# Experts' loop of a conformer/attention/MoE block: which engine evicts y, and where the first weight split stands

## The chip, the cores and the metric

One NeuronCore of a Trainium2 chip. The metric is the device time of one execution in microseconds, lower is better. All times below are of this one core.

## The reference

A transformer-like block over 1024 tokens of width 1024: a depthwise convolution branch, neighbourhood attention, a merge, and then a mixture of experts. The change lies in the last part, which is, cut down:

```
scores = sigmoid(hf @ w_router);  idx = top 8 of 64 experts (grouped);  wts = normalised scores * 2.5
slots: each expert's tokens padded to blocks of 128; slot_tok, slot_w, block_expert
for each block: xb = h_pad[tok]                                   # 128 x 1024
    y = (silu(xb @ w_gate[e]) * (xb @ w_up[e])) @ w_down[e]       # 256 wide inside
    yb = y * w[:, None]
routed = segment_sum(yb, slot_tok);  out = x + routed + shared
```

All is float32. Experts have 1024 x 256 gate and up matrices and a 256 x 1024 down matrix, 1 MB each.

## The kernel before, in words

Every engine has its own in-order program; semaphores tie them together. The experts' part is a loop over blocks of 128 slots, in every engine's program as `body(b, u)`, written out for four bodies (u = 0 to 3) and repeated by a loop over the count of blocks, which is known only at run time. A float32 product is made of three products of a rounded "hi" part and a "lo" rest, so each new expert's weights are split: ScalarE copies raw weights to `w_hi` (gate and up, four pieces of 128x1024, `split_hi`, L472) and to `dn_hi` (down, two pieces, `dn_split_hi`, L485), and VectorE subtracts to make `w_lo` (`split_lo`, L478) and `dn_lo` (`dn_split_lo`, L491). `first_block` does a split only where block b's expert is another than the block's before it, by a branch at run time. Experts have one or more blocks.

In body b the engines do this:

- TensorE: `down` of block b into banks ps4 and ps5 (L450), `turn_h` (L437, two transposes of block b+1's hidden rows), `turn_x` (L417, eight transposes of block b+3's tokens), `gate_up` of block b+2 (L430, 24 matmuls).
- ScalarE: `silu_act` for block b+1 (L612), one piece of w_hi for block b+3, the first half of y (L1287), `copy_hT` (L592), `copy_xT_act` (L586), the other three pieces of w_hi, the two pieces of dn_hi for block b+2. Where u = 0 it first reads three block-to-expert entries from memory.
- VectorE: `weigh` for block b+1 (L733), `next_rows` (L713), one piece of w_lo, the naming of the scatter rows (L1566), the second half of y (L1567), `copy_hT_lo` (L725), `copy_xT_dve` (L719), three pieces of w_lo, two of dn_lo.
- GpSimd: a gather of tokens for block b+5, and two scatters that add the halves of y into the result. The scatter of each half waits for the same half's scatter of the body before.
- SyncE: in order, for each expert, waits until the w_lo of the expert two back is done (its buffer is then free), loads gate and up (L297), waits for the last use of an older down buffer, loads down (L301), and waits for the gate/up load to land (L307) before it goes on.

`turn_h` waits for `weigh` (`hs_ready`), so a late VectorE holds TensorE there. `down` waits for both halves of the previous y (`y_evA`, `y_evD`). Raw gate/up weights have two buffers, w_hi and w_lo too.

```
        def split_hi(act, b, e, pieces):
            act.wait_ge(s["gu_here"], e + 1)
...
        def split_lo(dve, b, e, pieces):
            for j in pieces:
                dve.wait_ge(s["w_hi_ready"], PIECES * e + (1 + j))
```

Of the kernel before, what the change touches and what calls it, by code (L numbers as in the profile page):

```python
# [47 lines left out]
PIECES = 4  # L48
# [12 lines left out]
ACT = mybir.ActivationFunctionType  # L61
# [13 lines left out]
def build(nc, x, w_in, w_conv_out, w_attn_out, w_o, w_router, w_gate, w_up, w_down,  # L75
          w_sh_gate, w_sh_up, w_sh_down, mix_g, ffn_g, router_bias, bias_mid, bias_edge, small, consts, out):
    with ExitStack() as ctx:
# [19 lines left out]
        def parts(name, at, cols):  # L97
# [91 lines left out]
        y_sb = [slot_mem[:, 0:D], wring[:, 3 * D:4 * D]]  # L189
# [18 lines left out]
        ps = [ctx.enter_context(nc.psum_tensor(f"ps{i}", [P, 512], F32)) for i in range(8)]  # L208
# [10 lines left out]
            sh_done shs_ready shh_ready shT_done shT_ev shd_done acc_ready  # L219
            rt_step sel_ready sum_ready cum_done blk_done tab_ready  # L220
            tail_ready idx_ready pair_ready pair_done tok_w_out xg_in0 xg_in1 xg_in2 xg_in3 xT_done xT_hi xT_lo gu_done silu_ready hs_ready
            dn_hi_ready dn_lo_ready hsT_done hsT_hi_ready hsT_lo_ready y_done y_evA y_evD y_outA y_outD to_ready gl0 gl1 dl0 dl1 dl2 dl3 gu_here dn_here w_hi_ready w_lo_ready acc_first acc_out weight_ready""".split()}

        w_in_k = w_in.rearrange("(k p) n -> p k n", p=P)
        co_k = w_conv_out.rearrange("(k p) n -> p k n", p=P)
# [214 lines left out]
        def down(pe, b, par, e):  # L440
            pe.wait_ge(s["dn_lo_ready"], DN_PIECES * e + DN_PIECES)
            pe.wait_ge(s["hsT_lo_ready"], b + 2)
            pe.wait_ge(s["y_evA"], b + 1)
            pe.wait_ge(s["y_evD"], b + 1)
            for n in range(2):
                for k in range(KF):
                    cols = slice(F * par + P * k, F * par + P * k + P)
                    hi, lo = dn_cols(dn_hi, 2, e, k, n), dn_cols(dn_lo, NDN, e, k, n)
                    for i, (hp, wp) in enumerate(((hsT_hi, hi), (hsT_hi, lo), (hsT_lo, hi))):
                        mm = pe.matmul(ps[4 + n][:, :], hp[:, cols], wp, start=(k == 0 and i == 0), stop=(k == KF - 1 and i == 2))  # L450
            mm.then_inc(s["y_done"], 1)
# [4 lines left out]
        def dn_cols(w, ring, e, k, n):  # L456
            return w[:, bass.ds((e % ring) * DN + (k * D + 512 * n), 512)]

        def first_block(eng, b, e, e_before, split, pieces):

            if isinstance(b, int) and b == 0:
                split(eng, b, e, pieces)
            else:
                with eng.If(e > e_before):
                    split(eng, b, e, pieces)
# [142 lines left out]
        def silu_act(act, b, par):  # L608
            act.wait_ge(s["gu_done"], b + 2)
            if not (isinstance(b, int) and b == 0):  # L610
                act.wait_ge(s["hs_ready"], b)
            act.activation(silu2[par], ps[2 + par][:, 0:F], ACT.Silu).then_inc(s["silu_ready"], 1)  # L612
# [201 lines left out]
        def _(pool):  # L814
# [31 lines left out]
            nblk = pool.value_load(end_i[0:1, EXP - 1:EXP], min_val=0, max_val=MAXBLK)  # L846
# [3 lines left out]
            def body(b, u):  # L850
                named, returns = idx_s[:, 2 * (u % 2):2 * (u % 2) + 2], pool.to_reg(b + 1)

                gather(pool, b + 5, (u + 1) % 4, last_token)

                copied, before = pool.to_reg(b + 2), pool.to_reg(16 * b)
                pool.wait_ge(s["acc_first"], 16 * NT // 2)
                for n, (copy, done) in enumerate((("y_evA", "y_outA"), ("y_evD", "y_outD"))):
                    pool.wait_ge(s["acc_out"], 16 * NT // 2)
                    if n == 0:
                        pool.wait_ge(s["to_ready"], returns)  # L860
                    if not (isinstance(b, int) and b == 0):
                        pool.wait_ge(s[done], before)
                    pool.wait_ge(s[copy], copied)
                    pool.indirect_dma_start(out_half, bass.IndirectOffsetOnAxis(ap=named[:, n:n + 1], axis=0),  # L864
                                            y_sb[u % 2][:, 512 * n:512 * n + 512], None, bounds_check=last_half, oob_is_err=False, compute_op=ALU.add
                                            ).then_inc(s[done], 16)

            all_blocks(pool, nblk, body)
            pool.wait_ge(s["y_outA"], ((nblk + 3) // 4) * 64)
            pool.wait_ge(s["y_outD"], ((nblk + 3) // 4) * 64)  # L870

        @block.tensor
# [228 lines left out]
        def _(act):  # L1102
# [160 lines left out]
            nblk = act.value_load(end_i[0:1, EXP - 1:EXP], min_val=0, max_val=MAXBLK)  # L1263
# [16 lines left out]
            def body(b, u):  # L1280
                silu_act(act, b + 1, (u + 1) % 2)
                e_last, e_before, e = (expert_at(act, act_known, b, u, ahead) for ahead in act_known["ahead"])
                first_block(act, b + 3, e, e_before, split_hi, (0,))
                act.wait_ge(s["y_done"], b + 1)
                if not (isinstance(b, int) and b < 2):
                    act.wait_ge(s["y_outA"], 16 * b - 16)
                act.activation(y_sb[u % 2][:, 0:512], ps[4][:, :], ACT.Copy).then_inc(s["y_evA"], 1)  # L1287
                copy_hT(act, b + 1, (u + 1) % 2)
                copy_xT_act(act, b + 3, (u + 1) % 2)
                first_block(act, b + 3, e, e_before, split_hi, (1, 2, 3))  # L1290
                first_block(act, b + 2, e_before, e_last, dn_split_hi, range(DN_PIECES))

            all_blocks(act, nblk, body)

        @block.vector
        def _(dve):
# [102 lines left out]
            for it in range(4 * KD):  # L1400
                m, n = it // 2 % KD, it % 2
# [136 lines left out]
            nblk = dve.value_load(end_i[0:1, EXP - 1:EXP], min_val=0, max_val=MAXBLK)  # L1538
            dve.sem_inc(s["hs_ready"], 1)
            dve.sem_inc(s["hsT_lo_ready"], 1)  # L1540
            dve.sem_inc(s["y_evD"], 1)
            copy_xT_dve(dve, 0, 0)
            copy_xT_dve(dve, 1, 1)
            e1 = expert_of(dve, 1)
# [11 lines left out]
            def body(b, u):  # L1556
                e_last = expert_at(dve, dve_known, b, u, 1)
                weigh(dve, b + 1, (u + 1) % 4, e_last)
                next_rows(dve, b + 5, (u + 1) % 4)
                e_before, e = (expert_at(dve, dve_known, b, u, ahead) for ahead in (2, 3))  # L1560
                first_block(dve, b + 3, e, e_before, split_lo, (0,))
                dve.wait_ge(s["y_done"], b + 1)
                if not (isinstance(b, int) and b < 2):
                    dve.wait_ge(s["y_outA"], 16 * b - 16)
                    dve.wait_ge(s["y_outD"], 16 * b - 16)
                dve.tensor_copy(idx_s[:, 2 * (u % 2):2 * (u % 2) + 2], half_all[:, bass.ds(b * 2, 2)]).then_inc(s["to_ready"], 1)  # L1566
                dve.tensor_copy(y_sb[u % 2][:, 512:1024], ps[5][:, :]).then_inc(s["y_evD"], 1)  # L1567
                copy_hT_lo(dve, b + 1, (u + 1) % 2)
                copy_xT_dve(dve, b + 3, (u + 1) % 2)
                first_block(dve, b + 3, e, e_before, split_lo, (1, 2, 3))  # L1570
                first_block(dve, b + 2, e_before, e_last, dn_split_lo, range(DN_PIECES))

            all_blocks(dve, nblk, body)
# [66 lines left out]
```

## Time and profile before

| what | value |
|---|---|
| three runs | 1811.28, 1814.74, 1815.86 us; median 1814.74 |
| profiled execution, own time | 1809.5 us |
| its span, first to last instruction | 1807.7 us |
| granted TensorE clock, mean | 0.99 |
| TensorE / VectorE / ScalarE / GpSimd busy | 1716.1 / 1213.3 / 838.1 / 455.5 us |
| experts' loop, 92 bodies | 887.33 to 1800.60 us of the span |

A row of a timeline has the start in us from the span's start, the duration, the engine, the source line, the operation with its output and inputs, how often, and in brackets the idle time before it and what ended it. Neighbouring instructions of one kind are merged. Two instructions of an engine can overlap a little in the records, so that the distance of starts is shorter than a duration. PE is TensorE, PEld its weight loads, DVE VectorE, ACT ScalarE, POOL GpSimd, SPq the queue of SyncE.

### The profile page before, as it was taken

What the parts mean: (1) busy time and instruction counts of PE and PEld (TensorE: products, weight loads), DVE (VectorE), ACT (ScalarE), POOL (GpSimd) and SP (SyncE); (2) the same over time, 40 slices, a digit from 0 to 9 for tenths busy, and PEclk for the clock granted to TensorE, in tenths of its full rate; (3) what the DMA queues carried; (4) which work ended last, traced back from release to release, by engine and by line L of the source; (5) the groups of instructions that cost most, each with busy time, mean ns of one, the idle gap of its engine ahead of it and who ended that gap; (6) DMA issues with size and microseconds to landing.
All of it is one profiled execution on the core that took longest, in us unless ns stands there. A gap on an engine that the chain in (4) does not pass through costs nothing.

```text
span 1807.7 us, 30930 instructions
## 1 busy us (share of the span) xinstructions
PE 1716.1 (95%) x7987; PEld 1317.3 (73%) x7988; DVE 1213.3 (67%) x2080; ACT 838.1 (46%) x1370; POOL 455.5 (25%) x303
## 2 busy tenths in 40 slices
PE   6999998899999999999899998999999999998998
PEld 5788865687788845544687776787878878876776
DVE  5388668686422214549777888767777787788774
ACT  5212337612511112200556667655565665676663
POOL 0000000000000000000244455455445454453454
PEclk9999989999999999999999999999999999999999
DMA  4311111011133041320688999988798899899983
GB/s 160 94 47 47 41 30 42 7 52 37 36 109 101 18 158 60 153 107 35 215 275 280 300 315 365 324 256 280 218 293 272 286 289 288 278 346 343 312 263 44
DMA packets 112616, 324.25 MB, mean 179 GB/s; under 512 B 20592, under 2 KB 53488, under 8 KB 87600
## 3 DMA queue, kind: packets, MB, share of 16 engines
q1 hardware_dynamic: 69104, 242.94, 35.6%
q0 software_dynamic: 41440, 73.23, 18.1%
q10 hardware_dynamic: 2016, 7.34, 1.0%
q8 instruction: 34, 0.56, 0.1%
q14 instruction: 22, 0.18, 0.0%
HBM read 299.58 MB, written 56.89 MB: 197 GB/s over the span
## 4 chain that ended last, share of the span: by engine, by line
PE 72%; DMA 9%; ACT 5%; DVE 5%; issue 5%; DVEq 1%; ACTq 1%; SPq 0%; POOL 0%; POOLq 0%
PE ps L430 19%; PE ps L986 15%; PE ps L450 8%; DMA main<-w_up 7%; PE ps L1015 6%; PE ps L899 5%; PE ps L930 5%; PE ps L417 4%; PE ps L912 2%; PE ps L1004 2%; ACT w_hi L472 2%; PE ps L1074 1%; DVE w_lo L478 1%; PE ps L437 1%; PE ps L382 1%
## 5 line engine op out<-in xcount | busy, mean ns | idle before, releaser
L478 DVE TENSOR_TENSOR w_lo<-main,w_hi (+1 forms) x256 | 301.9, 1222 | 95.5 <-ACT w_hi L472 93.7
L430 PE MATMUL ps<-w_hi,x_hi 128*128 (+1 forms) x752 | 303.8, 404 | 8.6 <-issue 7.7
L472 ACT ACTIVATE w_hi<-main (+1 forms) x256 | 257.1, 1064 | 90.1 <-SPq L307 53.4
L430 PE MATMUL ps<-w_hi,x_lo 128*128 (+1 forms) x752 | 294.7, 392 | 0.0
L430 PE MATMUL ps<-w_lo,x_hi 128*128 (+1 forms) x752 | 294.4, 392 | 0.0
L864 POOL DMA_INDIRECT out<-slot_mem,rest x92 | 165.9, 1803 | 157.5 <-DMA out<-rest 75.3
L864 POOL DMA_INDIRECT out<-rest x92 | 168.7, 1834 | 131.0 <-DMA out<-slot_mem,rest 64.3
L328 POOL DMA_INDIRECT rest<-h_rows,rest x97 | 114.4, 1179 | 267.7 <-DVE rest L733 67.4
L430 PEld LDWEIGHTS ps<-w_hi,x_hi 128*128 128x128 f32 x752 | 142.3, 189 | 44.0 <-issue 17.4
L430 PEld LDWEIGHTS ps<-w_hi,x_lo 128*128 128x128 f32 x752 | 142.0, 189 | 30.5
L430 PEld LDWEIGHTS ps<-w_lo,x_hi 128*128 128x128 f32 x752 | 142.6, 190 | 27.0
L491 DVE TENSOR_TENSOR dn_lo<-main,dn_hi (+1 forms) x128 | 151.0, 1221 | 14.9 <-ACT dn_hi L485 14.6
L632 DVE SCALAR_TENSOR_TENSOR conv_u<-conv_in,sml,conv_u 128x1024 f32<-128x1024 f32 x120 | 153.8, 1282 | 2.6
L450 PE MATMUL ps<-dn_hi,hsT_lo 128*128 x368 | 143.4, 390 | 0.0
L450 PE MATMUL ps<-dn_hi,hsT_hi 128*128 x368 | 143.2, 389 | 0.0
L450 PE MATMUL ps<-dn_lo,hsT_hi 128*128 x368 | 143.2, 389 | 0.0
L719 DVE TENSOR_TENSOR x_lo<-ps,x_hi 128x512 fp32r<-128x512 f32 x190 | 122.0, 684 | 14.6 <-ACT x_hi L586 14.1
L485 ACT ACTIVATE dn_hi<-main (+1 forms) x128 | 128.6, 1061 | 0.0
L833 POOL DMA_DIRECT2D h_rows<-rest x1 | 0.9, 925 | 489.4 <-DVE rest L702 489.4
L1218 ACT ACTIVATE slot_mem<-ps 128x512 f32<-128x512 f32 x32 | 19.2, 599 | 206.8 <-PE ps L986 206.8
L586 ACT ACTIVATE x_hi<-ps 128x512 fp32r<-128x512 f32 x190 | 103.3, 598 | 25.0 <-PE ps L417 18.8
L1015 PE MATMUL ps<-wo_sb,merged 128*128 128x512 f32 x256 | 111.1, 593 | 0.0
(260 smaller groups left out, 3086.3 us busy)
## 6 DMA issues: line engine op xcount, KB each, us to landing
main<-w_gate SPq DMA_DIRECT2D x64, 1024.0 KB, 6.9
main<-w_up SPq DMA_DIRECT2D x64, 1024.0 KB, 10.2
main<-w_down SPq DMA_DIRECT2D x64, 1024.0 KB, 12.7
g_raw<-w_in SPq DMA_DIRECT2D x16, 512.0 KB, 3.8
x_first<-x SPq DMA_DIRECT2D x8, 512.0 KB, 7.7
ag_raw<-w_in SPq DMA_DIRECT2D x8, 512.0 KB, 7.1
wo_sb<-w_o SPq DMA_DIRECT2D x1, 4096.0 KB, 15.1
main<-x SPq DMA_DIRECT2D x8, 512.0 KB, 3.3
```

Source lines behind the costliest of these rows:

```text
L328: pool.indirect_dma_start(rows_in[u], None, h2_rows, bass.IndirectOffsetOnAxis(ap=idx_g[:, u:u + 1], axis=0), bounds_check=last_token, oob ...
L430: mm = pe.matmul(ps[2 + par][:, :], xp[:, cols], gu_cols(wp, e, k), start=(k == 0 and i == 0), stop=(k == KD - 1 and i == 2))
L450: mm = pe.matmul(ps[4 + n][:, :], hp[:, cols], wp, start=(k == 0 and i == 0), stop=(k == KF - 1 and i == 2))
L472: act.activation(w_hi[:, bass.ds((e % 2) * GU + j * PIECE, PIECE)], raw_gu[:, bass.ds((e % NGU) * GU + j * PIECE, PIECE)], ACT.Copy).then_ ...
L478: dve.tensor_tensor(w_lo[:, bass.ds((e % 2) * GU + j * PIECE, PIECE)], raw_gu[:, bass.ds((e % NGU) * GU + j * PIECE, PIECE)], w_hi[:, bass ...
L485: act.activation(dn_hi[:, bass.ds((e % 2) * DN + j * DN_PIECE, DN_PIECE)], raw_dn[:, bass.ds((e % NDN) * DN + j * DN_PIECE, DN_PIECE)], AC ...
L491: dve.tensor_tensor(dn_lo[:, bass.ds((e % NDN) * DN + j * DN_PIECE, DN_PIECE)], raw_dn[:, bass.ds((e % NDN) * DN + j * DN_PIECE, DN_PIECE) ...
L632: dve.scalar_tensor_tensor(out=conv_u[:, c, :], in0=src, scalar=w, in1=conv_u[:, c, :], op0=ALU.mult, op1=ALU.add).then_inc(s["conv_step"], 1)
L719: dve.tensor_tensor(x_lo[:, D * par + 512 * j:D * par + 512 * j + 512], ps[j][:, :], x_hi[:, D * par + 512 * j:D * par + 512 * j + 512], A ...
L864: pool.indirect_dma_start(out_half, bass.IndirectOffsetOnAxis(ap=named[:, n:n + 1], axis=0), y_sb[u % 2][:, 512 * n:512 * n + 512], None, ...
L986: mm = pe.matmul(ps[2 * (it % 2) + b][:, :], wp[:, k, :], xp[:, k, 512 * n:512 * n + 512], start=(k == 0 and i == 0), stop=(k == kk - 1 an ...
L1015: mm = pe.matmul(ps[2 * (i % 2) + n][:, :], merged[:, k, P * i:P * i + P], wo_sb[:, k, 512 * n:512 * n + 512], start=(k == 0), stop=(k == ...
```

## The change

ScalarE evicts both halves of y, one after the other, each ahead of its own semaphore (`y_evA`, and `y_evB`, the renamed `y_evD`) and each behind a wait for its own scatter of two bodies back. VectorE's copy of the second half goes, with its wait for `y_done`. The one piece of w_hi and w_lo that stood ahead of y moves behind the x copies on both engines, where all four pieces are now done in one run. The other engines change only in names.

```
@@ act body
-                first_block(act, b + 3, e, e_before, split_hi, (0,))
                 act.wait_ge(s["y_done"], b + 1)
-                if not (isinstance(b, int) and b < 2):
-                    act.wait_ge(s["y_outA"], 16 * b - 16)
-                act.activation(y_sb[u % 2][:, 0:512], ps[4][:, :], ACT.Copy).then_inc(s["y_evA"], 1)
+                for n, (copied, sent) in enumerate((("y_evA", "y_outA"), ("y_evB", "y_outB"))):
+                    if not (isinstance(b, int) and b < 2):
+                        act.wait_ge(s[sent], 16 * b - 16)
+                    act.activation(y_sb[u % 2][:, 512 * n:512 * n + 512], ps[4 + n][:, :], ACT.Copy).then_inc(s[copied], 1)
                 copy_hT(act, b + 1, (u + 1) % 2)
                 copy_xT_act(act, b + 3, (u + 1) % 2)
-                first_block(act, b + 3, e, e_before, split_hi, (1, 2, 3))
+                first_block(act, b + 3, e, e_before, split_hi, range(PIECES))
                 first_block(act, b + 2, e_before, e_last, dn_split_hi, range(DN_PIECES))
@@ dve body
-                first_block(dve, b + 3, e, e_before, split_lo, (0,))
-                dve.wait_ge(s["y_done"], b + 1)
                 if not (isinstance(b, int) and b < 2):
                     dve.wait_ge(s["y_outA"], 16 * b - 16)
-                    dve.wait_ge(s["y_outD"], 16 * b - 16)
+                    dve.wait_ge(s["y_outB"], 16 * b - 16)
                 dve.tensor_copy(idx_s[:, 2 * (u % 2):2 * (u % 2) + 2], half_all[:, bass.ds(b * 2, 2)]).then_inc(s["to_ready"], 1)
-                dve.tensor_copy(y_sb[u % 2][:, 512:1024], ps[5][:, :]).then_inc(s["y_evD"], 1)
                 copy_hT_lo(dve, b + 1, (u + 1) % 2)
                 copy_xT_dve(dve, b + 3, (u + 1) % 2)
-                first_block(dve, b + 3, e, e_before, split_lo, (1, 2, 3))
+                first_block(dve, b + 3, e, e_before, split_lo, range(PIECES))
                 first_block(dve, b + 2, e_before, e_last, dn_split_lo, range(DN_PIECES))
```

## Rows read from the trace of the kernel before

**Rows 1.** Busy table of the loop: engines' busy us, clock, DMA share, GB/s.
```profile
887.33:1800.60 913.27, 876.00 (x4233) 719.76 (x4231) 704.53 (x1020) 571.14 (x834) 443.95 (x276) 0.99 0.88 282
```

**Rows 2.** Timeline of TensorE, two bodies from 1310.00 and 1319.29.
```profile
1310.00 0.39 PE L450 MATMUL ps<-dn_hi,hsT_hi 128*128 x1
...
1319.29 0.39 PE L450 MATMUL ps<-dn_hi,hsT_hi 128*128 x1
...
1322.75 0.44 PE L437 MATMUL ps<-cst,gate_row 128*128 128x128 f32 x2 [0.58 <-DVE gate_row L733]
...
1324.33 0.49 PE L430 MATMUL ps<-w_hi,x_hi 128*128 x1 [0.27 <-issue]
...
1329.90 0.39 PE L450 MATMUL ps<-dn_hi,hsT_hi 128*128 x1
```

**Rows 3.** Waits of the weight loads in the loop: us in total, times, longest.
```profile
PEld ps L437 <- DVE gate_row L733: 22.0, 17, 2.9
```

**Rows 4.** Timeline of VectorE in the body from 1310.00 and after it.
```profile
1312.48 1.23 DVE L478 TENSOR_TENSOR w_lo<-main,w_hi  x1 [1.06 <-ACT w_hi L472]
...
1313.69 0.69 DVE L1567 COPY rest<-ps 128x512 f32<-128x512 f32 x1
...
1316.35 3.50 DVE L478 TENSOR_TENSOR w_lo<-main,w_hi  x3 [0.41 <-ACT w_hi L472]
1319.77 2.35 DVE L491 TENSOR_TENSOR dn_lo<-main,dn_hi  x2
1322.04 0.66 DVE L733 SCALAR_TENSOR_TENSOR gate_row<-rest,ps 128x256 f32<-128x256 f32 x1
...
1323.79 0.17 DVE L1566 COPY rest<-slot_mem 128x2 int32 x1 [1.09 <-DMA out<-rest]
```

**Rows 5.** Groups by line from 880 us on: busy us, mean ns, idle before.
```profile
L478 DVE TENSOR_TENSOR w_lo<-main,w_hi x252 | 297.3, 1222 | 95.5 <-ACT w_hi L472 93.7 <-issue 1.6
...
L1566 DVE COPY rest<-slot_mem 128x2 int32 (+1 forms) x92 | 15.6, 170 | 26.5 <-PE ps L450 20.1 <-DMA out<-rest 2.9 <-DMA out<-slot_mem,rest 2.2
...
L472 ACT ACTIVATE w_hi<-main x252 | 253.2, 1064 | 90.1 <-SPq L307 53.4 <-issue 36.7
L485 ACT ACTIVATE dn_hi<-main (+1 forms) x128 | 128.6, 1061 | 0.0
```

**Rows 6.** Timeline of ScalarE in the second long run: first w_hi pieces.
```profile
1638.40 1.06 ACT L472 ACTIVATE w_hi<-main  x1 [4.09 <-SPq L307]
...
1685.06 1.06 ACT L472 ACTIVATE w_hi<-main  x1 [3.97 <-SPq L307]
```

**Rows 7.** Timeline of ScalarE in the body from 1310.00 and after it.
```profile
1311.17 1.06 ACT L472 ACTIVATE w_hi<-main  x1 [0.59 <-issue]
1313.01 0.60 ACT L1287 ACTIVATE rest<-ps 128x512 f32<-128x512 f32 x1 [0.77 <-PE ps L450]
1313.50 0.38 ACT L592 ACTIVATE hsT_hi<-ps 128x256 fp32r<-128x256 f32 x1
1314.01 1.09 ACT L586 ACTIVATE x_hi<-ps 128x512 fp32r<-128x512 f32 x2
1314.99 2.96 ACT L472 ACTIVATE w_hi<-main  x3
...
1323.22 0.38 ACT L592 ACTIVATE hsT_hi<-ps 128x256 fp32r<-128x256 f32 x1 [0.33 <-PE ps L437]
```

**Rows 8.** Timeline of ScalarE in the body from 1242.64, where it ran late.
```profile
1246.57 0.38 ACT L592 ACTIVATE hsT_hi<-ps 128x256 fp32r<-128x256 f32 x1
1246.84 1.09 ACT L586 ACTIVATE x_hi<-ps 128x512 fp32r<-128x512 f32 x2
1247.79 2.97 ACT L472 ACTIVATE w_hi<-main  x3
```

**Rows 9.** Timeline of VectorE in the body from 1670.13.
```profile
1672.01 0.67 DVE L733 SCALAR_TENSOR_TENSOR rest<-rest,ps 128x256 f32<-128x256 f32 x1
```

**Rows 10.** Timeline of TensorE in the same body.
```profile
1674.33 0.49 PE L430 MATMUL ps<-w_hi,x_hi 128*128 x1 [0.22 <-issue]
```

More of the change, by code:

```diff
@@ L221, in build @@
             tail_ready idx_ready pair_ready pair_done tok_w_out xg_in0 xg_in1 xg_in2 xg_in3 xT_done xT_hi xT_lo gu_done silu_ready hs_ready
-            dn_hi_ready dn_lo_ready hsT_done hsT_hi_ready hsT_lo_ready y_done y_evA y_evD y_outA y_outD to_ready gl0 gl1 dl0 dl1 dl2 dl3 gu_here dn_here w_hi_ready w_lo_ready acc_first acc_out weight_ready""".split()}
+            dn_hi_ready dn_lo_ready hsT_done hsT_hi_ready hsT_lo_ready y_done y_evA y_evB y_outA y_outB to_ready gl0 gl1 dl0 dl1 dl2 dl3 gu_here dn_here w_hi_ready w_lo_ready acc_first acc_out weight_ready""".split()}
         w_in_k = w_in.rearrange("(k p) n -> p k n", p=P)
@@ L443, in down @@
             pe.wait_ge(s["y_evA"], b + 1)
-            pe.wait_ge(s["y_evD"], b + 1)
+            pe.wait_ge(s["y_evB"], b + 1)
             for n in range(2):
@@ L856, in body @@
                 pool.wait_ge(s["acc_first"], 16 * NT // 2)
-                for n, (copy, done) in enumerate((("y_evA", "y_outA"), ("y_evD", "y_outD"))):
+                for n, (copy, done) in enumerate((("y_evA", "y_outA"), ("y_evB", "y_outB"))):
                     pool.wait_ge(s["acc_out"], 16 * NT // 2)
@@ L869, in _ @@
             pool.wait_ge(s["y_outA"], ((nblk + 3) // 4) * 64)
-            pool.wait_ge(s["y_outD"], ((nblk + 3) // 4) * 64)
+            pool.wait_ge(s["y_outB"], ((nblk + 3) // 4) * 64)
         @block.tensor
@@ L1540, in _ @@
             dve.sem_inc(s["hsT_lo_ready"], 1)
-            dve.sem_inc(s["y_evD"], 1)
+            dve.sem_inc(s["y_evB"], 1)
             copy_xT_dve(dve, 0, 0)
```

## The prediction

> **What bounds the kernel now.** I read the busy table of the experts' loop first. The loop is the stretch from the first down matmul of body 0 to the end of the last gate/up matmuls: 913.27 us for 92 bodies [rows 1]. TensorE is busy in 876 us of it, yet busy time says little here, so the next view is the start of each body on TensorE. An undisturbed body lasts 9.29 us (1310.00 to 1319.29), the next one 10.61 us, because its turn_h starts at 1322.75 and not 2.72 us after the body's start, and the first gate/up matmul follows 5.04 us after the start in place of 3.73 [rows 2]. At 9.28 us each, 92 bodies would take 853.8; so 59.5 us of the loop are such stalls.
>
> What ends them: turn_h's weight load (L437) waits for weigh (L733) on VectorE, 17 times for this one of weigh's two outputs [rows 3]. VectorE's own timeline shows why weigh is late: it stands behind the end of the previous body's splits. In the body from 1310.00 the three w_lo pieces start at 1316.35, the two dn_lo pieces at 1319.77, end at 1322.12, and weigh starts at 1322.04 [rows 4]. This is a queue 12.12 us deep in a body of 9.29. But it isn't 12.12 us of work: in front of the split pieces VectorE idles for ScalarE's w_hi, 93.7 us in total [rows 5].
>
> There are four kinds of body, since a split is done only where the block's expert is new. w_hi has 252 instructions in this stretch, 63 experts of four pieces, one of them ahead of body 0: 62 bodies split gate/up. dn_hi has 128, 64 experts of two, one ahead: 63 bodies split down [rows 5]. On ScalarE's timeline only the last two bodies do neither, so 62 + 63 - 90 = 35 do both (call them B), 27 only gate/up (S), 28 only down (D). D is followed by S; of the 27 S, 12 are followed by D and 15 by a B; the other 20 B follow a B.
>
> Now the prices of before: a body behind an S or a D takes 9.28, and the 35 bodies behind a B take the rest, (913.27 - 57 x 9.28) / 35 = 10.98 each. That mean holds stalls like the 10.61, longer ones behind a B that is first of four (its ScalarE starts later), and waits for weights in two long runs of B: there the first w_hi waits 4.09 and 3.97 us for its load, and between 1638.40 and 1685.06 four experts pass, 11.67 us each [rows 6].
>
> **The change, part by part.**
>
> *VectorE loses the copy of y.* 0.69 us in each of 92 bodies [rows 4], 63 us of busy time. It isn't on the path: it stands ahead of hsT_lo and x_lo, which wait for ScalarE's copies, and ahead of w_lo, which waits for w_hi (0.41 us at 1316.35) [rows 4].
>
> *ScalarE gains the second half.* Consecutive copies start 0.49 us apart (1313.01 to 1313.50) [rows 7]. The first half still starts 3.01 into the body (down's end), the second at 3.50, the hsT copy at 4.00. The x copies then go back to back 0.27 later, and the splits start 0.95 behind them, as where ScalarE was late [rows 8]: 4.27 and 5.22. Before, these were 4.01 and 4.99 [rows 7]. So the second eviction costs 0.23 us of delay, the rest of its 0.6 lies beside turn_x.
>
> *The first piece moves to the end.* Before, it ran on ScalarE at 1311.17, in a gap before y was done, and on VectorE at 1312.48, also in a gap [rows 7, 4]. Both gaps stay, now empty: nothing else can fill them, as hsT and xT wait for TensorE's turns. Now four w_lo pieces follow x_lo. The first starts 1.36 behind the first w_hi (1314.99 to 1316.35), at 6.58; three pieces took 3.50 with a last one of 1.22, so the pitch is 1.14 and four take 4.64 [rows 4, 7]: end at 11.22, against 9.85 before. In a B the dn_lo pieces follow 0.08 before that and take 2.35: end at 13.49, against 12.12. The queue is 1.37 us deeper in 62 bodies, although VectorE has 0.69 less to do.
>
> *What that does to the next body.* Weigh starts 0.08 before the queue's end, and the first gate/up matmul 2.29 behind weigh's start (1322.04 to 1324.33) [rows 2, 4]. The same distance holds where weigh isn't late enough to hold turn_h visibly: weigh at 1672.01, gate/up at 1674.33 [rows 9, 10]. Undisturbed, gate/up starts 3.73 in.
> - Behind an S: weigh at 11.14 - 9.28 = 1.86, gate/up at 4.14, so +0.41: 9.69 in place of 9.28. 27 bodies.
> - Behind the first B of a run (a body of 9.69): weigh at 13.41 - 9.69 = 3.72, gate/up at 6.00: +2.27, 11.55. 15 bodies.
> - Behind a later B: its own copies hang on the late turn_h. In such a body the hsT copy starts 0.47 behind turn_h (1322.75 to 1323.22) [rows 2, 7], x 0.88 and the split a further 0.96 later. With turn_h at 4.43 the split starts at 6.74, w_lo at 8.10 to 12.74, dn_lo to 15.01; the next weigh is at 15.01 - 0.08 - 11.55 = 3.38 and the body 11.2. 20 bodies.
>
> *The waits that move.* ScalarE now waits ahead of its second half for the scatter of the B half two bodies back; queued behind that are the hsT and x copies. VectorE made this wait, and it was rarely last: 5.1 us in all on L1566 [rows 5], of which 1.09 at 1323.79, in a D with time to spare [rows 4]. I take nothing for it. TensorE's wait for both halves of y is met 5 us early. VectorE no longer waits for y_done before naming the scatter rows; GpSimd gets to_ready earlier, and waits for the copies or older scatters anyway.
>
> *Loads.* SyncE issues a gate/up load when the w_lo of two experts back is done, so it comes 1.37 us later. Outside the long runs the load has most of an expert's time to spare. Inside them SyncE waits for the previous landing, and the first piece is wanted at 6.7 into the body, where it was wanted from 1.2 on (1311.17) [rows 7]: 5.5 later, 4.1 net of the late issue. The 11.67 us of a load is longer than my 11.2, so loads catch up by 0.47 a body; the longer run has ten B and eats 3.8 of the 4.1 in eight steps. I take nothing, and 14 x 0.5 = 7 us as the upper end, if all B of the long runs are held by loads. From below: where a load is late, y, hsT and x no longer queue between the first piece and the others, which is 0.49 + 0.27 + 0.95 = 1.7 us back [rows 7, 8], but only if the body isn't held by the chain above.
>
> **The sum.** 92 - 27 - 15 - 20 = 30 bodies of 9.28 are 278.4; 27 of 9.69 are 261.6; 15 of 11.55 are 173.3; 20 of 11.2 are 224.0. Together 937.3, against 913.3: +24.0 us. Split, it is 27 x 0.41 = 11 from bodies behind an S and 35 x 0.37 = 13 from those behind a B, which were partly held before. The span goes from 1807.7 to 1831.7, the profiled execution's own time from 1809.5 to 1833.5; that execution was 5.2 below the median 1814.74, so the median becomes 1838.7.
>
> Two unknowns have bounds. The extra behind an S needs gate/up to be held by weigh; the hold begins with weigh at 3.73 - 2.29 = 1.44 and mine is at 1.86, so a small error there takes the 11 us away: +13. The two long runs may each end 1.7 earlier: +9 or +10. Above: +7 from loads, and a scatter wait of 1.09 in some five B: +36.
>
> **Rivals.**
> *The relief of VectorE decides (faster).* VectorE is the engine that holds TensorE, and 0.69 of its work goes. If its queue in a B were work end to end, 35 stalls would shrink by 0.69: -24 us, 1791. For it: VectorE's busy time in the loop, 704.5 us, is well above ScalarE's 571.1 [rows 1]. Against it: the 12.12 us contain the two waits for w_hi (1.06 and 0.41 in [rows 4]), and four pieces can't begin before ScalarE's x copies are done at 4.27 + 1.09 = 5.36; even with w_hi there, 5.36 + 4.64 - 0.08 + 2.35 = 12.27 is no less than 12.12. It decides once dn_lo ends less than 12.12 into an undisturbed B. The Trainium skill ("Perfetto Trace Analysis", Optimizing Scalar/DVE Operations) says that with VectorE saturated, moving work to ScalarE may pay; by that the result is this rival's. Chance 0.06, and 0.01 for less than that but still faster.
> *The loads give it back (no change).* ScalarE waits 53.4 us for landings [rows 5]; at some 4 us each [rows 6] that is 13 bodies. If each kept the 1.7, that is -22, and with +24 it leaves +2: 1817. Against it: a run of loads is a chain of its own, and only its end is passed on. Chance 0.08.
> *ScalarE's new wait spreads (slower still).* If the B scatter of two bodies back holds ScalarE's second half by 1.09, as VectorE was held at 1323.79 [rows 4], in 20 bodies with nothing to cover it: +22 on top, 1861. Against it: that row's 5.1 us in 92 bodies. Chance 0.06.
>
> **How the numbers follow.** The forecast of +24 has 0.79, with its own range +9 to +36: 1823 to 1851. The rivals hold the rest, 0.07 on the fast side, 0.08 at no change, 0.06 above. The range given is 1821 to 1852. About 0.3% (5.4 us) is what a measurement here tells from nothing. Faster 0.07, same 0.08, slower 0.85.
>
> **What would show it.** Right: behind an S the first gate/up matmul at about 4.1; behind a B weigh at 3.4 to 3.7 and bodies of 11.2 to 11.5; the last w_lo 11.2 into an undisturbed body; VectorE's busy time 63 us less; the loop about 937 us. Wrong: w_lo ending before 10.5, a B whose next weigh starts below 2.8, ScalarE idle on a scatter ahead of the second half, or split bodies of the long runs starting on the load's landing.

## The result and the profile after

The changed kernel takes 1837.96 us (median of 4 runs, 1835.04 to 1842.2) against 1813.01 us before (4 runs, 1809.54 to 1815.86). The ratio is 1.0136, 95% interval [1.0114, 1.0159]: slower by 1.4%. Its profiled execution took 1836.82 us, with a span of 1835.0 us, 27.3 us over the span before. Between the medians it is 25.0 us: the profiled execution of before was 3.5 us under its median, this one 1.1.

The page's busy table after (span share, instructions):

```profile
PE 1723.9 (94%) x7987; PEld 1318.1 (72%) x7988; DVE 1168.8 (64%) x1988; ACT 874.8 (48%) x1462; POOL 454.1 (25%) x303
```

The loop's stretch after, in the columns of [rows 1]:

```profile
886.95:1827.90 940.95, 883.52 (x4233) 720.31 (x4231) 660.10 (x928) 607.90 (x926) 442.58 (x276) 0.99 0.86 274
```

The loop is 27.7 us longer. VectorE's busy time in it fell by 44.4 us and ScalarE's rose by 36.8, yet neither shows what the change cost. The starts of the bodies do. TensorE in the body behind the first B of a run, the twin of [rows 2] (its own first matmul is at 1333.74, that of the B ahead of it at 1324.10):

```profile
1333.74 0.39 PE L450 MATMUL ps<-dn_hi,hsT_hi 128*128 x1
...
1338.16 0.44 PE L437 MATMUL ps<-cst,gate_row 128*128 128x128 f32 x2 [1.54 <-DVE gate_row L733]
...
1339.74 0.49 PE L430 MATMUL ps<-w_hi,x_hi 128*128 x1 [0.27 <-issue]
...
1345.31 0.39 PE L450 MATMUL ps<-dn_hi,hsT_hi 128*128 x1
```

("issue" is idle time that the profile puts down to no other engine or transfer.) The body is 11.57 us; in [rows 2] it was 10.61. VectorE from the B's start on, the twin of [rows 4]:

```profile
1328.51 0.42 DVE L725 TENSOR_TENSOR hsT_lo<-ps,hsT_hi 128x256 fp32r<-128x256 f32 x1 [1.91 <-ACT hsT_hi L592]
1329.00 1.29 DVE L719 TENSOR_TENSOR x_lo<-ps,x_hi 128x512 fp32r<-128x512 f32 x2
1330.64 4.63 DVE L478 TENSOR_TENSOR w_lo<-main,w_hi  x4 [0.35 <-ACT w_hi L472]
1335.19 2.35 DVE L491 TENSOR_TENSOR dn_lo<-main,dn_hi  x2
1337.46 0.65 DVE L733 SCALAR_TENSOR_TENSOR gate_row<-rest,ps 128x256 f32<-128x256 f32 x1
```

And ScalarE, the twin of [rows 7]:

```profile
1327.11 1.09 ACT L1287 ACTIVATE rest<-ps 128x512 f32<-128x512 f32 x2 [2.43 <-PE ps L450]
1328.08 0.39 ACT L592 ACTIVATE hsT_hi<-ps 128x256 fp32r<-128x256 f32 x1
1328.35 1.11 ACT L586 ACTIVATE x_hi<-ps 128x512 fp32r<-128x512 f32 x2
1329.30 3.93 ACT L472 ACTIVATE w_hi<-main  x4
```

Two empty stretches are to be seen: ScalarE waits 2.43 us ahead of y and VectorE 1.91 us ahead of hsT_lo. Before, each was partly filled by the first piece (1311.17 in [rows 7], 1312.48 in [rows 4]). Now all pieces stand behind it: w_lo ends 11.17 us into the body and dn_lo 13.44, where before they ended at 9.85 and 12.12. The idle time has moved in the groups by line as well (columns as in [rows 5]):

```profile
L478 DVE TENSOR_TENSOR w_lo<-main,w_hi x252 | 291.9, 1220 | 21.6 <-ACT w_hi L472 21.6
...
L725 DVE TENSOR_TENSOR hsT_lo<-ps,hsT_hi 128x256 fp32r<-128x256 f32 x93 | 39.5, 424 | 123.7 <-ACT hsT_hi L592 123.7
...
L472 ACT ACTIVATE w_hi<-main x252 | 247.1, 1081 | 0.0
```

VectorE's idle time ahead of w_lo fell from 95.5 to 21.6 us, and 123.7 us now stand ahead of hsT_lo. ScalarE's 53.4 us of waits for loads [rows 5] are gone.

Measured from one first down matmul to the next, by the four classes of the prediction (loop total minus the three listed classes is the fourth, which includes the last two bodies):

| class | bodies | before, mean | after, mean | forecast, mean | moved | forecast sum | measured sum |
|---|---|---|---|---|---|---|---|
| behind an S | 27 | 9.32 | 9.71 | 9.69 | +10 | 261.6 | 262.1 |
| behind the first B of a run | 15 | 10.71 | 11.84 | 11.55 | +17 | 173.3 | 177.6 |
| behind a later B | 20 | 11.10 | 11.10 | 11.2 | 0 | 224.0 | 222.0 |
| the others | 30 | 9.30 | 9.31 | 9.28 | 0 | 278.4 | 279.3 |

Behind an S the median is 9.67; five such bodies of 9.83 to 10.08 lift the mean. Two of the other means hold dips of the clock. In the changed kernel three bodies behind a first B take 13.1 us, 1.6 us more than their gate/up start explains (a body ends 5.57 us behind it elsewhere); the median of the class is 11.57. Before, three bodies behind a later B took 13.41, 14.10 and 13.58, of which 1.0, 1.4 and 1.3 us are such a dip; the medians of that class are 10.65 before and 11.12 after. Without the dips, 4.8 us after and 3.7 before, the first B moved by 12 and the later B by 4: a net 1 us of the 27 is the clock's.

### The profile page after: what moved, and what is told of

Its sections match the earlier page's. It is cut to its first block and busy times, and to the rows that moved or that the text cites. A ratio compares the mean times of both kernels' runs of the same rounds, so it can differ in the third digit from the quotient of the medians.

```text
span 1835.0 us, 30560 instructions
## 1 busy us (share of the span) xinstructions
PE 1723.9 (94%) x7987; PEld 1318.1 (72%) x7988; DVE 1168.8 (64%) x1988; ACT 874.8 (48%) x1462; POOL 454.1 (25%) x303
## 5 line engine op out<-in xcount | busy, mean ns | idle before, releaser
L430 PE MATMUL ps<-w_hi,x_hi 128*128 (+1 forms) x752 | 304.3, 405 | 12.0 <-issue 10.0
L478 DVE TENSOR_TENSOR w_lo<-main,w_hi (+1 forms) x256 | 296.5, 1220 | 21.6 <-ACT w_hi L472 21.6
L430 PE MATMUL ps<-w_hi,x_lo 128*128 (+1 forms) x752 | 295.5, 393 | 0.0
L430 PE MATMUL ps<-w_lo,x_hi 128*128 (+1 forms) x752 | 295.3, 393 | 0.0
L472 ACT ACTIVATE w_hi<-main (+1 forms) x256 | 251.0, 1080 | 0.0
L864 POOL DMA_INDIRECT out<-slot_mem,rest x92 | 173.7, 1888 | 107.4 <-DMA out<-rest 54.9
L328 POOL DMA_INDIRECT rest<-h_rows,rest x97 | 103.0, 1061 | 382.2 <-DVE gate_row L733 85.4
L430 PEld LDWEIGHTS ps<-w_hi,x_hi 128*128 128x128 f32 x752 | 142.3, 189 | 53.5 <-issue 26.6
L430 PEld LDWEIGHTS ps<-w_hi,x_lo 128*128 128x128 f32 x752 | 142.4, 189 | 30.8
L430 PEld LDWEIGHTS ps<-w_lo,x_hi 128*128 128x128 f32 x752 | 142.4, 189 | 27.1
L725 DVE TENSOR_TENSOR hsT_lo<-ps,hsT_hi 128x256 fp32r<-128x256 f32 x93 | 39.5, 424 | 123.7 <-ACT hsT_hi L592 123.7
```

Of the source, the lines that this page charges most:

```text
L328: pool.indirect_dma_start(rows_in[u], None, h2_rows, bass.IndirectOffsetOnAxis(ap=idx_g[:, u:u + 1], axis=0), bounds_check=last_token, oob ...
L430: mm = pe.matmul(ps[2 + par][:, :], xp[:, cols], gu_cols(wp, e, k), start=(k == 0 and i == 0), stop=(k == KD - 1 and i == 2))
L472: act.activation(w_hi[:, bass.ds((e % 2) * GU + j * PIECE, PIECE)], raw_gu[:, bass.ds((e % NGU) * GU + j * PIECE, PIECE)], ACT.Copy).then_ ...
L478: dve.tensor_tensor(w_lo[:, bass.ds((e % 2) * GU + j * PIECE, PIECE)], raw_gu[:, bass.ds((e % NGU) * GU + j * PIECE, PIECE)], w_hi[:, bass ...
L725: dve.tensor_tensor(hsT_lo[:, F * par:F * par + F], ps[7][:, 0:F], hsT_hi[:, F * par:F * par + F], ALU.subtract).then_inc(s["hsT_lo_ready" ...
```

## The experiments

e1 to e4, e5 to e8 and e9 to e12 are three groups. The kernel before ran again beside each (medians 1812.84, 1815.09 and 1816.23 us), so kernels of different groups are compared by "over before", the ratio with its 95% interval, and not by their times. Class means are read as in the table above.

### 1. Only the evictions, or only the split

**Only the evictions (e1).** The changed kernel, with the first piece put back ahead of y on both engines:

```
+                first_block(act, b + 3, e, e_before, split_hi, (0,))
                 act.wait_ge(s["y_done"], b + 1)
...
-                first_block(act, b + 3, e, e_before, split_hi, range(PIECES))
+                first_block(act, b + 3, e, e_before, split_hi, (1, 2, 3))
```

and the same for `split_lo` on VectorE.

> ScalarE evicts both halves of y, the first w_hi and w_lo piece stay ahead of y, as before. Theory (depth of VectorE's queue at the body's end sets the stall behind a split body): ScalarE's last pieces start about 0.23 us later than before, w_lo ends at 10.08 in place of 9.85 and dn_lo at 12.35 in place of 12.12 into an undisturbed body. Nothing behind an S, at most 0.23 us behind each of 35 B, and up to 0.6 us back in B that are first of four, where w_lo stood behind VectorE's own y copy: -3 to +6 us against before, about 1815 us. Rival (VectorE's relief decides): -24 us. Rival (the second eviction on ScalarE is what costs): the whole +25 us.

Measured: 1813.81 us, 1.0002 [0.9987, 1.0016] over before. All but the last 7.5 us of e1's loop, and its w_lo group:

```profile
886.00:1800.00 914.00, 872.02 (x4207) 716.86 (x4206) 659.46 (x926) 607.61 (x923) 426.71 (x273) 0.99 0.88 282
```

```profile
L478 DVE TENSOR_TENSOR w_lo<-main,w_hi x252 | 297.6, 1223 | 111.1 <-ACT w_hi L472 104.9 <-issue 6.2
```

VectorE is busy 45 us less than before and no time is won: its idle time ahead of w_lo grew from 95.5 to 111.1 us. In an undisturbed B w_lo ends at 10.09 and dn_lo at 12.36, 0.24 later than before; that is what the second eviction costs on ScalarE. In the trace the body behind a first B lasts 10.93 in place of 10.71; some 3 us in all, it doesn't show in the medians. The rival in which VectorE's relief decides is refuted.

**Only the split (e2).** The kernel before, with all four pieces in one run, and VectorE still evicting its half:

```
-                first_block(act, b + 3, e, e_before, split_hi, (0,))
...
-                first_block(act, b + 3, e, e_before, split_hi, (1, 2, 3))
+                first_block(act, b + 3, e, e_before, split_hi, range(PIECES))
```

and the same on VectorE.

> All four pieces of w_hi and w_lo in one run at the body's end, but VectorE still evicts the second half of y. Theory: the w_lo run starts at 6.35 as before and is one piece of 1.14 us longer, so it ends at 10.99, dn_lo at 13.26. Behind an S weigh starts at 1.63, 0.19 past the point of 1.44 where gate/up is held: 27 x 0.19 = 5 us. Behind a first B about +0.9 us, 15 bodies, 13 us; behind a later B little: +18 to +22 us against before, about 1833 us, most of the changed kernel's loss. Rival (the eviction costs): no more than +5 us.

Measured: 1830.9 us, 1.0094 [1.0069, 1.0118]. VectorE, from the x copies of an undisturbed B (starting 1322.87) on:

```profile
1327.52 1.29 DVE L719 TENSOR_TENSOR x_lo<-ps,x_hi 128x512 fp32r<-128x512 f32 x2 [0.31 <-ACT x_hi L586]
1329.15 4.63 DVE L478 TENSOR_TENSOR w_lo<-main,w_hi  x4 [0.35 <-ACT w_hi L472]
1333.70 2.35 DVE L491 TENSOR_TENSOR dn_lo<-main,dn_hi  x2
1335.97 0.65 DVE L733 SCALAR_TENSOR_TENSOR gate_row<-rest,ps 128x256 f32<-128x256 f32 x1
```

w_lo ends at 10.91 and dn_lo at 13.18. The class means are 9.50 behind an S, 11.72 behind a first B, 11.18 behind a later B. So the moved piece alone costs 17 us of the 25. The 0.25 us by which the evictions delay the splits (6.28 to 6.53) cost nothing measurable by themselves (e1), but on top of the moved piece they come to the remaining 8: the body behind an S goes on from 9.50 to 9.71. Its gate/up is held already in e2 (9.50 against 9.32 before), and from there each further delay of weigh is paid; before, weigh had room.

**ScalarE early, VectorE late (e3).** The changed kernel with ScalarE's first w_hi piece back ahead of y, and VectorE's four w_lo pieces still in one run: the ScalarE lines of e1's diff alone.

> The changed kernel with one edit: ScalarE's first w_hi piece back in the gap ahead of y; VectorE's w_lo pieces all stay in the run. Theory: the run no longer waits for the first w_hi, it starts right behind x_lo, at about 6.2 in place of 6.53, and is four pieces long: w_lo ends at 10.8, dn_lo at 13.05. Behind an S weigh starts at 1.44 and gate/up isn't held (27 x 0.37 = 10 us back against the changed kernel); behind a B 0.1 to 0.4 back each: 10 to 17 us below the changed kernel, 1821 to 1828 us, still above before. Rival (ScalarE's late w_hi is the cause, not VectorE's place in the queue): as good as before, 1813 us. Rival (only VectorE's order counts): unchanged, 1838 us.

Measured: 1827.45 us, 1.0069 [1.0044, 1.0093]. VectorE in the same place, an undisturbed B starting at 1318.73:

```profile
1323.63 1.29 DVE L719 TENSOR_TENSOR x_lo<-ps,x_hi 128x512 fp32r<-128x512 f32 x2
1324.84 4.62 DVE L478 TENSOR_TENSOR w_lo<-main,w_hi  x4
1329.38 2.35 DVE L491 TENSOR_TENSOR dn_lo<-main,dn_hi  x2
```

No wait for w_hi is left in front of w_lo, and it starts only 0.43 us earlier than in the changed kernel: w_lo ends at 10.72, dn_lo at 13.00. The steps can be told apart: in e1, with both pieces early, w_lo ends at 10.09 in an undisturbed B; with VectorE's piece late as well (e3) at 10.72; with both late at 11.17. So the place in VectorE's queue is worth 0.63 us of queue and the place on ScalarE 0.44, and in time each has about half: of the changed kernel's 25 us e3 gives back 12, and the place in VectorE's queue keeps the rest.

### 2. Other work for the empty stretch

**Down's split in the gap (e4).** If the empty stretch ahead of y is the loss, the two down pieces should fit there. Both engines do them for block b+1 instead of for b+2 at the end:

```
                 silu_act(act, b + 1, (u + 1) % 2)
+                first_block(act, b + 1, e_last, e_now, dn_split_hi, range(DN_PIECES))
...
                 next_rows(dve, b + 5, (u + 1) % 4)
+                first_block(dve, b + 1, e_last, e_now, dn_split_lo, range(DN_PIECES))
...
-                first_block(act, b + 2, e_before, e_last, dn_split_hi, range(DN_PIECES))
-                first_block(dve, b + 2, e_before, e_last, dn_split_lo, range(DN_PIECES))
```

> The changed kernel, with the two down pieces moved from the body's end into the gap that the change left empty: behind silu on ScalarE and behind weigh on VectorE, now for block b+1 in place of b+2 (needed by the next body's down). Theory: VectorE's queue ends with w_lo in every split body, at 11.16, as in an S. Then no body behind a split waits for more than weigh at 1.8: 9.67 us for 62 bodies, 9.30 for 30, 878.5 us, except where loads bind: in the two long runs of B at 11.67 an expert, 14 x 2 = 28 us more. Together 880 to 907 us of loop against 941 and 913: 1780 to 1807 us, likeliest 1798. Rival (loads or the clock bind behind most B, not VectorE): about 1813 us or above. Rival (down pieces in the gap delay the hsT and x copies, as they wait for silu and weigh): w_lo ends at 12 or later, and the time is near 1838 us.

Measured: 1806.06 us, 0.9966 [0.9948, 0.9983]: the sign turns, but the forecast in numbers, 1798 as the likeliest of 1780 to 1807, was too good. VectorE in and behind a split body:

```profile
1318.92 4.63 DVE L478 TENSOR_TENSOR w_lo<-main,w_hi  x4 [0.34 <-ACT w_hi L472]
1324.32 0.68 DVE L733 SCALAR_TENSOR_TENSOR gate_row<-rest,ps 128x256 f32<-128x256 f32 x1 [0.77 <-issue]
1325.02 2.36 DVE L491 TENSOR_TENSOR dn_lo<-main,dn_hi  x2
```

The run of w_lo pieces is now the end of the queue (11.17 into an undisturbed B), and the down pieces follow weigh. Behind a first B the mean falls from 11.84 to 9.46. But behind an S it rises to 10.13, and behind a later B it is still 10.49. Two things are to be seen that may be part of it, neither of them tested by itself: a 0.77 us "issue" ahead of weigh, where VectorE now reads one expert's number more than before, and the long runs of B, where loads hold the splits again (17.5 us of ScalarE's waits on the load's landing, L307, 9 times).

**The order of turns.** In the prediction gate/up follows weigh's start by 2.29 us, and I took turn_h and turn_x for the content of that distance. If that is so, turn_x can go ahead of turn_h, as its tokens are there early, and 1 us of the hold goes with it. e5 is the changed kernel with this order on TensorE and with the x copies ahead of the hsT copies on ScalarE and VectorE; e6 is the same on e4; e7 on the kernel before.

```
-                turn_h(pe, b + 1, (u + 1) % 2)
                 turn_x(pe, b + 3, (u + 3) % 4)
+                turn_h(pe, b + 1, (u + 1) % 2)
                 gate_up(pe, b + 2, u % 2, expert_of(pe, b + 2))
```

e8 is e6 with VectorE's additional read of an expert moved behind weigh:

```
-                e_now, e_last = (expert_at(dve, dve_known, b, u, ahead) for ahead in (0, 1))
+                e_last = expert_at(dve, dve_known, b, u, 1)
                 weigh(dve, b + 1, (u + 1) % 4, e_last)
                 next_rows(dve, b + 5, (u + 1) % 4)
+                e_now = expert_at(dve, dve_known, b, u, 0)
```

> The changed kernel with one more change: TensorE does turn_x ahead of turn_h, and both other engines copy x ahead of hsT. Theory: gate/up is held by weigh only because turn_h and the eight turns of turn_x stand between them; with turn_x in front, the first gate/up follows weigh's start by 2.29 - 1.03 = 1.26 us, so it is on time for weigh up to 2.47. Behind an S (weigh at 1.8) nothing is lost: 27 x 0.37 = 10 us back. Behind a first B weigh at 4.1 gives 5.4 and a body of 10.9 in place of 11.6, and behind a later B the splits no longer hang on turn_h: 10.1 in place of 11.1, where loads allow (11.67 in the long runs). Together 25 to 45 us under the changed kernel: 1793 to 1813 us. Rival (ready weights or the clock hold gate/up, not weigh): no change, 1838 us. Rival (hsT's copies become the last ahead of down): within 10 us of 1838.

> The down pieces in the gap (as in the run before) and turn_x first. Theory: VectorE's queue ends at 11.16, weigh starts at 1.8 to 2.4, below 2.47: no body is held by weigh, all are 9.3 (856 us for 92), plus loads: some 28 us in the long runs and scatter waits of about 10. Loop 880 to 900, time 1775 to 1795 us. Rival (loads and scatters set what is left): no better than 1803.

> The kernel before with turn_x first and x copied first, nothing else. Theory: queue end 12.1, weigh 2.8 behind a B, only 0.3 past 2.47: 35 bodies fall from 11.0 to 9.6 except under loads: 20 to 45 us under before, 1768 to 1793 us. Then the changed kernel's place for the first piece still costs against it: e5 minus this should be 10 to 25 us. Rival: the change's loss is gone once turn_h isn't in front, e5 equal to this.

> As e6, with VectorE's read of block b's expert (needed for the down pieces only) behind weigh in the first of four bodies. In e4 weigh started at 2.9 and not 1.8 there where this read stood ahead of it. Theory: up to 0.7 us in those first-of-four bodies that follow a split where weigh would otherwise pass 2.47: 0 to 5 us under e6. Rival: hidden, the same as e6.

| kernel | median us | over before |
|---|---|---|
| e5 | 1828.12 | 1.0071 [1.0054, 1.0087] |
| e6 | 1803.63 | 0.9941 [0.9922, 0.996] |
| e7 | 1812.77 | 0.9992 [0.9972, 1.0012] |
| e8 | 1804.49 | 0.9942 [0.9921, 0.9962] |

e5 was expected at 1793 to 1813 and missed by 15 us or more, though it gives back 12 of the changed kernel's 25 us. e6 (1775 to 1795) and e7 (1768 to 1793) missed as well, by 9 and 20 us. In e7 the stall mostly changed its place: TensorE's weight loads wait 12.1 us for weigh, where it was 43.0 before, but the "issue" time ahead of gate/up rose from 17.2 to 37.3 us. e5's weight loads behind a weigh that started at 980.19:

```profile
979.09 1.02 PEld L417 LDWEIGHTS ps<-cst,rest 128*128 128x128 f32 x8
980.90 0.20 PEld L437 LDWEIGHTS ps<-cst,rest 128*128 128x128 f32 x2 [0.79 <-DVE rest L733]
982.21 0.19 PEld L430 LDWEIGHTS ps<-w_hi,x_hi 128*128 128x128 f32 x1 [1.11 <-issue]
```

turn_x is done early, as meant, nothing stands between turn_h and gate/up, and still gate/up starts 1.31 us behind turn_h and 2.03 behind weigh. What fills the time is on the same engine's sequencer, its reading of block b+2's expert number, which picks the weights of `gate_up`:

```profile
L332 PEldq FUSED_REGOPS  x2: 46/98/151, 980.9 to 981.4; - x2
L332 PEldq TENSOR_LOAD <-rest x1: 297/297/297, 981.0 to 981.0; - x1
L332 PEldq SEQ_ASSERT  x1: 18/18/18, 981.6 to 981.6; - x1
```

(In these rows: duration in ns as min/median/max, then first and last start in us.) The read takes 0.7 us to its end, and gate_up's own five waits with their register work (L421 to L430) take the 0.6 us up to 982.21. What the read follows is weigh, not turn_h: where weigh is early, at 0.90 into a body, it starts at 1.74, far ahead of turn_h at 3.60; behind a late weigh (at 3.67) it starts at 4.48. In an order with turn_x behind turn_h this lies beside turn_x, and looks like turn_x's own time. So the 2.29 us was right as a distance, and the cause that I gave for it was wrong. e8's change of VectorE's read adds nothing that can be told from e6 (0.9942 against 0.9941).

### 3. The read of the expert, moved

e9 is the changed kernel with one line moved on TensorE, the read set ahead of turn_h; e10 is the kernel before with the same, e11 is e8 with the same, and e12 is e4 with it and with e8's later read on VectorE.

```
                 down(pe, b, u % 2, expert_of(pe, b))
+                e_ahead = expert_of(pe, b + 2)
                 turn_h(pe, b + 1, (u + 1) % 2)
                 turn_x(pe, b + 3, (u + 3) % 4)
-                gate_up(pe, b + 2, u % 2, expert_of(pe, b + 2))
+                gate_up(pe, b + 2, u % 2, e_ahead)
```

> The changed kernel; TensorE reads the expert of its next gate/up ahead of turn_h in place of behind turn_x. The run with turn_x first showed gate/up some 2.1 us behind weigh's start whatever stood between, and the trace of the changed kernel has this read (0.6 us) start only when turn_h's wait is over. Theory: the read and the waits behind it are what holds gate/up; with it ahead, the first gate/up follows turn_h by 1.03, weigh's start by 1.74. Behind an S (weigh at 1.8) nothing is left of the 0.37; in each of 27 runs of split bodies about 0.4 to 0.55 us come back, but inside a run of B nothing, as VectorE's queue sets its pace: 10 to 15 us under the changed kernel, about 1825 us. Rival (address arithmetic or the weights hold it): no change, 1838 us.

> The same read moved in the kernel before. There only bodies behind a B are held: 15 runs by about 0.55, and three or four bodies behind an S by 0.3: 6 to 10 us under before, 1803 to 1809 us. Rival: no change.

> Down pieces in the gap, turn_x first, VectorE's late read, and TensorE's early read. Theory: weigh at 1.8 to 2.4 no longer holds anything; what is left above 9.3 a body is loads and scatters in the long runs, some 30 to 40 us. Loop 885 to 895: 1780 to 1795 us, 8 to 20 under the same kernel without the early read. Rival (loads and scatters set it all): 1804 us.

> Down pieces in the gap with turn_h still first, VectorE's late read and TensorE's early read. Theory: weigh at 1.8 is just under the point (3.73 - 1.74 = 1.99) from which gate/up is held, so this is as good as with turn_x first: 1780 to 1797 us. Rival: 1806 us as without the read.

| kernel | median us | over before |
|---|---|---|
| e9 | 1828.39 | 1.0062 [1.004, 1.0083] |
| e10 | 1813.45 | 0.9973 [0.9947, 0.9999] |
| e11 | 1796.36 | 0.9888 [0.9857, 0.992] |
| e12 | 1800.14 | 0.9919 [0.9886, 0.9952] |

TensorE in e9 behind a first B (body from 1327.12, weigh at 1331.18):

```profile
1331.89 0.44 PE L437 MATMUL ps<-cst,gate_row 128*128 128x128 f32 x2 [1.88 <-DVE gate_row L733]
1332.16 1.04 PE L417 MATMUL ps<-cst,rest 128*128 128x128 f32 x8
1332.95 0.48 PE L430 MATMUL ps<-w_hi,x_hi 128*128 x1
```

Gate/up starts 0.79 us behind turn_x's start, where in the changed kernel it is 1.30 (1338.44 to 1339.74), with no "issue" gap, and 1.77 behind weigh, in place of 2.28. Behind an S weigh starts at 1.8, as late as in the changed kernel, and yet the body lasts 9.31 and not 9.71: the whole +10 us behind an S was this read, held until weigh was done. turn_h itself wasn't held there: it starts 2.72 into the body in both kernels, as in an undisturbed one. The waits of the weight loads in the loop tell the same. First before, then after (us in total, times, longest); in e9 there is no such wait:

```profile
PEld ps L430 <- issue: 17.2, 37, 0.7
```

```profile
PEld ps L430 <- issue: 26.3, 62, 0.7
```

Before, gate/up is late in this way behind the 35 B and little else; after, behind all 62 split bodies. Inside runs of B nothing is won (11.10 and 11.10). There the copies, and with them the splits, hang on turn_h itself, and turn_h on weigh.

e10 was expected 6 to 10 us under before, and its ratio stands for 5, with an interval that almost reaches 1. e11 (1780 to 1795 expected) and e12 (1780 to 1797) came out 1 and 3 us above their ranges. In e11, with turn_x first and the read early, the first gate/up follows a late weigh by 1.30 us (1650.74 to 1652.04): this is the 1.26 that e5 had been expected to show. Moving turn_x alone took this distance from 2.28 to 2.03 us, moving the read alone to 1.77, and both to 1.30: turn_x and the read lie side by side behind weigh, and each hid a part of what the other costs.

e11 is the fastest kernel of the study, 1.1% below the kernel before: the evictions and the run of four as in the change, down's split in the gap, turn_x first, and the read early. What holds it now is in part to be seen on ScalarE, in a long run of B (body from 1646.16):

```profile
1651.41 0.60 ACT L1289 ACTIVATE slot_mem<-ps 128x512 f32<-128x512 f32 x1 [0.46 <-DMA out<-slot_mem,rest]
1654.88 0.60 ACT L1289 ACTIVATE slot_mem<-ps 128x512 f32<-128x512 f32 x1 [2.87 <-DMA out<-slot_mem,rest]
...
1656.59 3.92 ACT L472 ACTIVATE w_hi<-main  x4
```

The second half of y waits 2.87 us for its scatter of two bodies back, and the splits behind it start 10.4 us into the body. The waits of ScalarE in e11 that end with a DMA (us in total, times, longest):

```profile
ACT rest L1289 <- DMA out<-rest: 40.7, 23, 3.2
...
ACT slot_mem L1289 <- DMA out<-slot_mem,rest: 29.5, 20, 2.9
...
ACT w_hi L472 <- SPq L307: 9.1, 4, 3.3
```

With two smaller groups of the same kind (7.1 us in 3 waits, 4.4 in 2) the scatters hold ScalarE for 81.7 us in 48 waits; in the changed kernel it was 26.4 us in 12. Whether faster scatters or earlier loads would win more there was not tried.

## Why the prediction was right, and where it wasn't

The forecast was 1838.7 with 0.85 on slower; the median is 1837.96, and the loop 940.95 against 937.3. That the median came out within 1 us is partly luck. The profiled execution was forecast at 1833.5 and took 1836.82; the distance from it to the median was taken over from before as 5.2 us and was 1.1. Step by step:

- **VectorE's copy removed: nothing.** Right; e1 has 45 us less VectorE work in the loop and 1.0002. The Trainium skill ("Perfetto Trace Analysis", Optimizing Scalar/DVE Operations) says that offloading to ScalarE may make sense if VectorE is saturated. Here VectorE was busy 77% of the loop (704.5 of 913.3) and always the one that TensorE waited for, but it idled 95.5 us ahead of w_lo, 93.7 of them for ScalarE [rows 5]; it was late, not full. One sign did not come: VectorE's busy time was to fall by 63 us and fell by 44.4. In the records each copy overlaps its neighbours by 0.09 us on either side (in the body from 1310.00 the naming ends at 1313.78, the copy runs from 1313.69 to 1314.38, and hsT_lo starts at 1314.29). So 0.51 us of each was busy time of its own, 47 us in all.
- **The splits in one run.** Right to 0.1 us: splits from 5.20 (forecast 5.22), w_lo from 6.54 to 11.17 (6.58 to 11.22), dn_lo done at 13.44 (13.49).
- **Behind an S: +11.** Measured +10, weigh at 1.80 and gate/up at about 4.1 (1.86 and 4.14). The size was right, as the 2.29 us were measured; what they consist of was not known. It isn't turn_h and turn_x alone; with the read moved (e9) the whole term vanishes at the same weigh.
- **Behind a B: +13, mis-sized in its parts.** I set one mean, 10.98, for all 35 of before. They were 10.71 behind a first B and 11.10 behind a later one. So the first B's term is +17 (15 x 1.13) and the later B's 0, or +12 and +4 with the dips of the clock taken out. The step that failed is the price of before; the prices of after (11.55 and 11.2) are near what was measured. The later B's lost so little because the loads that had held the long runs ran beside the deeper queue: the longer run, ten B and the D that ends it, took 122.6 us before and 121.5 after, while ScalarE's waits for loads went from 53.4 us to 0. That is the second rival's mechanism. Its size in the prediction rests on a misreading: the 53.4 us were taken for 13 waits of 4 us and are 22 waits, the longest 4.4. It took away the rise inside the long runs; it could not pay for the rest. No experiment separates the loads there: this is read from the two traces alone.
- **Waits that move: nothing.** Nearly: ScalarE waits 26.4 us for scatters in the changed kernel, in 12 waits, where before it waited 4.5 in 4. VectorE's own wait for them (L1564) is 22.5 us and covered. The third rival's price of 22 on top did not come, but its mechanism, one of the prediction's signs of being wrong, is there, and it grows in e11.
- **Not in the sum: the clock.** The dips make my price behind a first B too small by 4.8 / 15 = 0.3 us. As the kernel before has three of its own, they make only 1 us of the difference.

Measured less forecast by class is +0.5, +4.3, -2.0 and +0.9, together the 3.7 us by which the loop is longer than forecast.

What stays open: why the body behind an S is 10.1 in e4, where VectorE's queue behind an S is no deeper than in the changed kernel. The added read on VectorE was named for it, and e8 moved that read with no gain that shows. TensorE's read has a share: with both moved (e12) the median behind an S falls from 9.81 to 9.31. The mean stays at 9.81, from a few bodies with a late weigh.

## What to carry to other kernels

Ask of a loaded engine how much of its queue is waiting: taking work from it wins nothing if that work stood beside a wait, and a piece moved out of a gap lengthens the queue where it goes, here by 1.07 us for a piece of 1.14. An empty stretch that a producer forces (here ahead of y and hsT) is a place for work; refilling it with the down split turned +1.4% into -0.3%. And where a matmul starts late with "issue" in front of it, look at the sequencer's register reads ahead of it: one that stands behind a semaphore wait can be moved ahead of it, which gave back 13 of the changed kernel's 25 us (e9).

## What the hardware showed that was not expected

**A register read costs time on TensorE's path.** The read of an expert's number is one load of about 0.30 us from memory and two register operations, 0.7 us in all, and it ran only after the wait ahead of turn_h was met, in the changed kernel too (turn_h at 1338.16 above). That wait is L435:

```profile
L435 PEldq EVENT_SEMAPHORE  x1: 51/51/51, 1333.1 to 1333.1; - x1
```

```profile
L332 PEldq FUSED_REGOPS  x2: 46/101/156, 1338.4 to 1338.9; - x2
L332 PEldq TENSOR_LOAD <-rest x1: 301/301/301, 1338.5 to 1338.5; - x1
L332 PEldq SEQ_ASSERT  x1: 18/18/18, 1339.1 to 1339.1; - x1
```

The Trainium skill ("Perfetto Trace Analysis", Sequencer Loop) tells that the sequencer pushes an engine instruction into a queue, where it waits for semaphores, and starts a control instruction itself. By that alone the read need not wait for weigh; in these traces it did.
**The clock.** In the loop the granted TensorE clock falls to 0.50 (1.2 GHz of 2.4) three times in the kernel before and three times in the changed one, for about 3.4 us each, while the mean stays 0.99. In the changed kernel all three follow a stall of TensorE behind a first B; before, they follow the longest stalls of the runs of B (weigh 4.4 to 4.7 us into the body), each behind a w_hi piece that had waited 3.59, 4.44 and 3.78 us for its load. Not every stall of that length is followed by one. One of the three in the changed kernel and one of before, columns as in [rows 1]:

```profile
1096.00:1099.00 3.00, 3.00 (x8) 2.35 (x8) 2.64 (x4) 3.00 (x5) 0.77 (x1) 0.50 1.03 343
```

```profile
1662.00:1666.00 4.00, 3.90 (x17) 2.96 (x16) 3.00 (x6) 4.00 (x7) 1.92 (x2) 0.59 1.08 327
```

The matmuls in the first:

```profile
1096.97 0.63 PE L430 MATMUL ps<-w_lo,x_hi 128*128 x1
1097.40 0.63 PE L430 MATMUL ps<-w_hi,x_lo 128*128 x1
```

They start 0.43 us apart there and 0.23 elsewhere.
